# A conformer stage whose last depthwise-convolution tile moves to TensorE, with a new division of the taps among three engines

### Which function is being tuned?

```python
def conformer_conv_mixer(h, w_in, dw_w, dw_b, ln_g, ln_b, w_out):
    a, g, z = jnp.split(h @ w_in, 3, axis=-1)          # 1024 -> 3 x 1024
    y = a * jax.nn.sigmoid(g)
    y = depthwise_conv_centered(y, dw_w, dw_b)         # 31 taps per channel
    y = jax.nn.silu(layer_norm(y, ln_g, ln_b))
    return (y * jax.nn.silu(z)) @ w_out
# each layer: x = layer_norm(ALPHA * x + gate * mixer(h), ...), h = x * (1 + scale) + shift
```

### What was edited?

Tiles 0 to 6 are convolved as before, with 8 taps on VectorE, 10 on GpSimd (one new `tensor_mul`) and 13 on ScalarE. Tile 7 is convolved on TensorE: GpSimd builds 31 diagonal matrices of its taps with one `affine_select`, and 31 products with windows of `y` accumulate in PSUM; VectorE adds bias and pivot. Products z5, z6 and z7 come after the statistics of the second layer norm. The z sigmoids are made four tiles at a time (the second four as SiLU, in the layer norm's stage). GpSimd's `x1` tiles go between its tap products, its centring of half of the rows waits for the root, and 14 products whose result nobody reads come in the first layer norm's wait. Taps and edge are loaded ahead of the weights.

```diff
-    TAPS_ACT = 16
-    TAPS_DVE = CONF_KW - TAPS_ACT
+    TAPS_DVE, TAPS_POOL = 8, 10
+    FIRST_ACT = TAPS_DVE + TAPS_POOL
+    TAPS_ACT = CONF_KW - FIRST_ACT
-    SIGMOID_AFTER = 10
+    SIGMOID_AFTER = 8
-    for t in range(3):
+    for t in range(2):
         ORDER += [("z", t), ("ag", 4 + t)]
-    ORDER += [("half", 0), ("z", 3), ("ag", KT - 1)] + [("z", t) for t in range(4, KT)]
+    ORDER += [("z", 2), ("half", 0), ("ag", KT - 2), ("z", 3), ("ag", TAIL), ("z", 4), ("tail", 0)]
+    UNITS += range(U_Z + EARLY_GATES, U_OUT)
+    GATES_AFTER = (TAIL - 1, 2)
+    WARM_NORM = 14
-    Z_BANKS = (3, 4, 5, 7)
+    Z_BANKS = (3, 4)
+        diag = m.sb("diag", [P, CONF_KW, P])
-        y = m.sb("y", [P, 2, WIN])
+        y = m.sb("y", [P, 3, WIN])
+        def tap_product(engine, t, first, taps_n):
+
+            row = y[:, slot(t), first:first + OWN]
+            windows = bass.AP(row.tensor, row.offset, [row.ap[0], [1, OWN], [1, taps_n]])
+            return engine.tensor_mul(prod[:, t % 2, :, first:first + taps_n], windows,
+                                     taps[:, t, first:first + taps_n].unsqueeze(1).broadcast_to([P, OWN, taps_n]))
...
+        def keep_warm(times, bank):
+
+            for _ in range(times):
+                nc.tensor.matmul(ps[:, bank, 0:P], mean_w[:], mean_w[:], start=True, stop=True)
...
         average(ps[:, 6, 0:WIN], sq[:, KT - 1, :], False, True).then_inc(var_ready, 1)
+        keep_warm(WARM_NORM, 7)
...
+            elif kind == "tail":
+
+                pe.wait_ge(diag_done, 1)
+                pe.wait_ge(glu_done, KT)
+                pe.wait_ge(cpivoted, 1)
+                for k in range(CONF_KW):
+                    last = nc.tensor.matmul(ps[:, 6, 0:OWN], diag[:, k, :], y[:, slot(TAIL), k:k + OWN], start=k == 0,
+                                            stop=k == CONF_KW - 1)
+                last.then_inc(tail_ready, 1)
...
-        square(KT - 2)
-        deviation(KT - 1).then_inc(cshift_ready, 1)
-        square(KT - 1).then_inc(cvar_ready, 1)
+        square(TAIL - 1)
+        deviation(TAIL).then_inc(cshift_ready, 1)
+        square(TAIL).then_inc(cvar_ready, 1)
+        for t in range(EARLY_GATES, KT):
+            gate_product(t)
...
+            if kt == HALF:
+
+                act.wait_ge(z_ready, KT)
+                nc.scalar.activation(z_s[:, HALF:KT, :], z_half(1), ACT.Silu).then_inc(sigz_done, 1)
...
+        pool.wait_ge(const_in, 32)
+        nc.gpsimd.affine_select(out=diag[:], in_=taps[:, TAIL, :].unsqueeze(2).broadcast_to([P, CONF_KW, P]),
+                                compare_op=ALU.is_equal, fill=0.0, base=0, pattern=[[0, CONF_KW], [-1, P]],
+                                channel_multiplier=1).then_inc(diag_done, 1)
...
-        def centre_half(x, by, n, shifted, squared, done):
-
-            pool.wait_ge(shifted, 1)
-            pool.wait_ge(squared, 5)
+        def centre_half(x, by, n, root, done):
+
+            pool.wait_ge(root, 1)
...
-        for kt in range(KT):
-            nc.gpsimd.tensor_scalar(x1[:, kt, :], res[:, kt, CENTRE], cols[:, AGAIN, kt:kt + 1],
-                                    cols[:, ABIAS, kt:kt + 1], ALU.mult, ALU.add).then_inc(x1_done, 1)
-        for t in range(1, KT):
-            mask(t)
-        centre_half(conv, own_shift, OWN, cshift_done, csq_done, ccentred_pool)
+        for t in range(TAIL):
+            pool.wait_ge(glu_done, t + 1)
+            if t >= 2:
+
+                pool.wait_ge(conv_done, t - 1)
+            tap_product(nc.gpsimd, t, TAPS_DVE, TAPS_POOL).then_inc(pool_done, 1)
+            mask(t + 1)
+            if t < HALF:
+                for kt in (2 * t, 2 * t + 1):
+                    nc.gpsimd.tensor_scalar(x1[:, kt, :], res[:, kt, CENTRE], cols[:, AGAIN, kt:kt + 1],
+                                            cols[:, ABIAS, kt:kt + 1], ALU.mult, ALU.add).then_inc(x1_done, 1)
+        centre_half(conv, own_shift, OWN, cstd_done, ccentred_pool)
...
+            if ct + 1 == TAIL:
+                glu(TAIL)
...
-            if ct + 1 < KT:
+            tap_product(nc.vector, ct, 0, TAPS_DVE).then_inc(mult_done, 1)
+            if ct + 1 < TAIL:
                 glu(ct + 1)
...
+            dve.wait_ge(pool_done, ct + 1)
             nc.vector.tensor_reduce(conv[:, ct, :], prod[:, ct % 2, :, 0:terms], AX.X, ALU.add).then_inc(conv_done, 1)
...
-        gate_bank(0)
+        early_gates()
+        dve.wait_ge(tail_ready, 1)
+        nc.vector.scalar_tensor_tensor(out=conv[:, TAIL, :], in0=ps[:, 6, 0:OWN], scalar=vcol(V_DWB, TAIL),
+                                       in1=prod[:, 0, :, SLOT], op0=ALU.add, op1=ALU.add).then_inc(conv_done, 1)
```

More of the change, by code:

```diff
@@ L1020, in conformer @@
     N_UNITS = 5 * KT
+    TAIL = KT - 1
+    EARLY_GATES = HALF + 1
     ORDER = [("ag", t) for t in range(4)]
-    for t in range(3):
+    for t in range(2):
         ORDER += [("z", t), ("ag", 4 + t)]
-    ORDER += [("half", 0), ("z", 3), ("ag", KT - 1)] + [("z", t) for t in range(4, KT)]
+    ORDER += [("z", 2), ("half", 0), ("ag", KT - 2), ("z", 3), ("ag", TAIL), ("z", 4), ("tail", 0)]
     UNITS = list(range(U_AG))
     for kind, t in ORDER:
-        UNITS += {"ag": [U_AG + 2 * t, U_AG + 2 * t + 1], "z": [U_Z + t], "half": []}[kind]
+        UNITS += {"ag": [U_AG + 2 * t, U_AG + 2 * t + 1], "z": [U_Z + t], "half": [], "tail": []}[kind]
+    UNITS += range(U_Z + EARLY_GATES, U_OUT)
     UNITS += range(U_OUT, N_UNITS)
     at_unit = {u: n for n, u in enumerate(UNITS)}
-    GATES = {3: {8: 0}, 5: {8: 1}, 6: {1: 2, 5: 3, 8: 4}, 7: {2: 5, 6: 6, 10: 7}}
+    GATES_AFTER = (TAIL - 1, 2)
+    WARM_NORM = 14
     PIECES = [(0, 1), (1, 2), (2, 4), (4, 6), (6, 8)]
     PIECE_OF = [n for n, (a, b) in enumerate(PIECES) for _ in range(a, b)]
-    Z_BANKS = (3, 4, 5, 7)
+    Z_BANKS = (3, 4)
     FIN_ACT, FIN_POOL, FIN_DVE = (0, 1, 2, 4), (3, 5), (6, 7)
@@ L1045, in conformer @@
         sq = m.sb("sq", [P, KT, WIN])
-        h1 = m.sb("h1", [P, KT, WIN])
-        conv = m.sb("conv", [P, KT, OWN])
-        z_s = m.sb("z_s", [P, KT, OWN])
         half_sum = m.sb("half_sum", [P, WIN])
@@ L1055, in conformer @@
         rstd = m.sb("rstd", [P, WIN])
-        y = m.sb("y", [P, 2, WIN])
-        sig = m.sb("sig", [P, 2, WIN])
         taps = m.sb("taps", [P, KT, CONF_KW])
@@ L1064, in conformer @@
         keep.spare_prob = m.sb("spare_prob", [P, LT])
+        diag = m.sb("diag", [P, CONF_KW, P])
+        h1 = m.sb("h1", [P, KT, WIN])
+        conv = m.sb("conv", [P, KT, OWN])
+        z_s = m.sb("z_s", [P, KT, OWN])
+        y = m.sb("y", [P, 3, WIN])
+        sig = m.sb("sig", [P, 2, WIN])
         x1 = m.sb("x1", [P, KT, OWN])
@@ L1074, in conformer @@
         unit_in = [m.sem(f"unit_in{n}") for n in range(RING)]
-        set_done, col_done, x_scaled = m.sems("set_done col_done x_scaled")
+        set_done, col_done, x_scaled, diag_done, tail_ready = m.sems("set_done col_done x_scaled diag_done tail_ready")
         (o_ready, res_done, res_summed, half_ready, pivoted, dev_summed, shift_ready, sq_done, sq_summed, var_ready) = m.sems(
@@ L1079, in conformer @@
             "shift_done var_done std_done rstd_done centred centred_pool scaled h1_done x1_done")
-        c_ready, z_ready, sig_done, sig_masked, sigz_done, zs_done, glu_done, mult_done, prod_done, conv_done = m.sems(
-            "c_ready z_ready sig_done sig_masked sigz_done zs_done glu_done mult_done prod_done conv_done")
+        c_ready, z_ready, sig_done, sig_masked, sigz_done, zs_done, glu_done, mult_done, pool_done, prod_done, conv_done = m.sems(
+            "c_ready z_ready sig_done sig_masked sigz_done zs_done glu_done mult_done pool_done prod_done conv_done")
         (chalf_ready, slot_done, cpivoted, csq_done, cshift_ready, cvar_ready, cshift_done, cvar_done, cstd_done, crstd_done,
@@ L1103, in z_psum, with z_half, slot @@
         def z_psum(t):
-            at = t // len(Z_BANKS) * OWN
-            return ps[:, Z_BANKS[t % len(Z_BANKS)], at:at + OWN]
+            at = t % HALF * OWN
+            return ps[:, Z_BANKS[t // HALF], at:at + OWN]
+        def z_half(n):
+            return ps[:, Z_BANKS[n], 0:HALF * OWN].rearrange("p (t n) -> p t n", t=HALF)
+        def slot(t):
+            return t % 2 if t < TAIL else 2
         def vcol(base, kt):
             return vec[:, base + kt:base + kt + 1]
+        def tap_product(engine, t, first, taps_n):
[3 more added lines that the diff above has]
+                                     taps[:, t, first:first + taps_n].unsqueeze(1).broadcast_to([P, OWN, taps_n]))
         def final_tile(engine, kt):
@@ L1116, in on_sync @@
         sp.dma_start(xw[:], io["x_win"]).then_inc(xw_in, 16)
+        sp.dma_start(taps[:], io["taps"]).then_inc(const_in, 16)
+        sp.dma_start(edge[:], io["edge"]).then_inc(const_in, 16)
         for n, u in enumerate(UNITS):
@@ L1129, in on_sync @@
             sp.dma_start(unit[:, n % RING, :], io["w_f"][2 * HEADS + u]).then_inc(unit_in[n % RING], 16)
-            if n == U_AG:
```

(96 more changed lines are left out.)

### What does the profiler show before the change?

The page is one execution under the profiler, slowest core; times in us unless marked ns, Lnnn a source line. Parts: engine busy times, 40 slices in busy tenths (PEclk is TensorE's granted clock), DMA queues, the critical chain, the costliest instruction groups (busy, mean ns, idle before and its releaser), DMA issues.

```text
span 531.8 us, 7922 instructions; the slowest of 8 cores (519.8 to 531.8 us)
## 1 busy us (share of the span) xinstructions
PE 475.7 (89%) x3140; PEld 441.1 (83%) x3140; DVE 349.4 (66%) x452; ACT 257.8 (48%) x475; POOL 149.9 (28%) x108
## 2 busy tenths in 40 slices
PE   2388999998799999999999999999999969996293
PEld 2388989988789988988978988988989969996292
DVE  0336447368686657887876877874862545999944
ACT  2555653324643443463453463453465147888522
POOL 1666454005053201432402433402203124001113
PEclk9996778888688889999999999999999989999587
DMA  6897782035345112218313217111118977884001
GB/s 207 285 295 225 237 288 82 25 98 156 118 143 173 41 52 108 88 36 247 108 39 120 71 50 247 71 39 41 41 41 238 315 259 223 252 244 154 0 2 39
DMA packets 21205, 73.09 MB, mean 137 GB/s; under 512 B 2736, under 2 KB 4144, under 8 KB 21040
## 3 DMA queue, kind: packets, MB, share of 16 engines
q1 hardware_dynamic: 21168, 72.58, 43.1%
HBM read 72.05 MB, written 0.52 MB: 136 GB/s over the span
## 4 chain that ended last, share of the span: by engine, by line
PE 67%; DVE 11%; issue 7%; POOL 6%; DMA 4%; ACT 4%; SPq 0%; POOLq 0%; DVEq 0%; ACTq 0%
PE keep_ps L306 20%; PE keep_ps L297 16%; PE keep_ps L1149 13%; PE keep_ps L336 6%; PE keep_ps L314 4%; PE keep_ps L368 3%; DMA at_unit<-in_w_shift 3%; POOL at_straight L777 2%; PE keep_ps L357 2%; DVE cf_conv L1568 2%; DMA at_unit<-in_w_scale 2%; DVE at_prob L846 1%; POOL at_turned L777 1%; POOL at_prob L756 1%; DVE at_weight L840 1%
## 5 line engine op out<-in xcount | busy, mean ns | idle before, releaser
L306 PE MATMUL keep_ps<-at_wv_hi,at_h_hi 128*128 128x256 f32 x320 | 94.2, 294 | 0.0
L306 PE MATMUL keep_ps<-at_wv_lo,at_h_hi 128*128 128x256 f32 x320 | 93.0, 290 | 0.0
L306 PE MATMUL keep_ps<-at_wv_hi,at_h_lo 128*128 128x256 f32 x320 | 92.8, 290 | 0.0
L831 DVE TENSOR_REDUCE at_peak<-keep_ps 79x1 f32<-79x1280 f32 x32 | 47.5, 1486 | 48.3 <-PE keep_ps L336 48.3
L627 ACT ACTIVATE at_prob<-keep_ps,at_peak 79x1280 f32<-79x1280 f32 x28 | 37.2, 1327 | 82.9 <-DVE at_peak L831 46.3
L756 POOL TENSOR_SCALAR at_prob<-at_prob,at_weight 79x1280 f32<-79x1280 f32 x16 | 21.3, 1333 | 173.5 <-DVE at_weight L840 173.1
L306 PEld LDWEIGHTS keep_ps<-at_wv_hi,at_h_lo 128*128 128x128 f32 x320 | 64.9, 203 | 0.0
L306 PEld LDWEIGHTS keep_ps<-at_wv_hi,at_h_hi 128*128 128x128 f32 x320 | 64.2, 201 | 0.7
L306 PEld LDWEIGHTS keep_ps<-at_wv_lo,at_h_hi 128*128 128x128 f32 x320 | 64.2, 201 | 0.0
L1149 PE MATMUL keep_ps<-cf_h,cf_unit 128*128 128x158 f32 (+1 forms) x384 | 50.8, 296 | 4.1 <-ACT cf_h L1310 4.1
L297 PE MATMUL keep_ps<-at_h_hi,at_wk_hi 128*128 128x512 f32 (+1 forms) x192 | 52.8, 387 | 1.8 <-DVE at_h_lo L819 1.8
(11 more groups left out here) (189 smaller groups left out, 901.5 us busy)
## 6 DMA issues: line engine op xcount, KB each, us to landing
cf_unit<-in_w_f SPq DMA_DIRECT2D x40, 512.0 KB, 6.5
at_unit<-in_mod_t SPq DMA_DIRECT2D x32, 512.0 KB, 6.0
at_unit<-in_w_f SPq DMA_DIRECT2D x16, 512.0 KB, 3.8
st_xs<-in_x_t SPq DMA_DIRECT2D x8, 640.0 KB, 8.2
at_unit<-in_w_scale SPq DMA_DIRECT2D x8, 512.0 KB, 6.9
at_unit<-in_w_shift SPq DMA_DIRECT2D x8, 512.0 KB, 6.6
at_kv_raw<-in_w_k SPq DMA_DIRECT2D x8, 512.0 KB, 6.1
at_kv_raw<-in_w_v SPq DMA_DIRECT2D x8, 512.0 KB, 5.3
```

Source lines behind the costliest of these rows:

```text
L306: last = nc.tensor.matmul(out, h[:, kt, tok], w[:, kt // 4, cols], start=(kt == 0 and part == 0), stop=(kt == KT - 1 and part == 2))
L831: nc.vector.tensor_reduce(peak[0:QROWS, s:s + 1], ps[0:QROWS, bank:bank + 3, :].rearrange("p b n -> p (b n)")[:, 0:LT], AX.X, ALU.max, neg ...
```

### How long did it take before?

| | before |
|---|---|
| median of three runs | 528.63 us |
| the profiled execution | 533.58 us; span of its slowest core 531.8 us |
| spans of the eight cores | 519.8 to 531.8 us |
| PE (TensorE matmul) busy | 475.7 us, 89% |
| DVE (VectorE) busy | 349.4 us, 66% |
| ACT (ScalarE) busy | 257.8 us, 48% |
| POOL (GpSimd) busy | 149.9 us, 28% |
| first `ag` product begins | 434.04 us |
| first GLU product (`cf_y`) begins | 441.06 us |
| last convolution reduction begins | 493.68 us, takes 4.42 us |
| output projection begins | 503.88 us |

### What happened to the run time?

New time over old: 0.9647, so faster.

| | before | after |
|---|---|---|
| median | 528.74 us | 509.74 us |
| lowest and highest of four runs | 528.03 and 530.26 | 509.10 and 510.07 |
| ratio (95% interval) | 1 | 0.9647 (0.9623 to 0.967) |
| the profiled execution | 533.58 us | 510.05 us |
| span of its slowest core | 531.8 us | 508.3 us |

The profiled execution of before was disturbed on four cores during the attention (their clock was low for its first 200 us), so only differences from the start of the attention's last gate product (DVE line 999) to the end of the span are taken from it. That stretch is called the stage here; on the slowest core of before it begins at 414.1 us.

What follows compares the result with a forecast made beforehand. VectorE was taken to set the convolution's pace, with TensorE idling through the second layer norm. Terms -8.2 + 0.5 - 2 - 1 gave about -10.7 us, kept at -10: 518.5 us, range 515 to 523.5.

Steps and rivals of the forecast that it cites:

- the idle products in the first layer norm's wait: Ahead of the first `ag` product, which ran at a mean clock of 0.76: idle products there may give 1 us.
- VectorE sets the pace of the convolution, 6.5 us a tile, and 5.75 with eight taps: First GLU product to last reduction: eight VectorE taps cost 1.15 us instead of 2.15; seven tiles save 5.2 us.
- GpSimd's tap product hides behind the reduction, 3.4 us: Convolution tiles: GpSimd's 1,280 elements cost about 3.4 us, run beside VectorE's reduction and do not set the pace.
- The strongest way to the other side: Convolution: GpSimd's product takes 6.8 us and sets the pace, 7 to 8.4 us a tile, about 532 us; slower has 0.04.
- The tail on TensorE and the statistics behind it, 6.5 - 1.5 - 2 = 3 us: Eighth tile leaves VectorE, saving 6.5 us; TensorE's tail ends 1.5 us after the seventh reduction, statistics add about 2.
- The gate products in the second layer norm's wait give back 0.5 us: Second layer norm: three gate products take 5.4 us, against 4.9 from statistics to first gated tile; 0.5 us lost.
- A warm output projection, 2 us: Output projection's first 72 records took 10.85 us, would make 8.1; TensorE kept busy up to it brings some 2 us.

### Why was the prediction wrong in size?

The direction was right and the sum too small: 10 us forecast, 19.0 measured (528.74 to 509.74 us, ratio 0.9647). The stage, from the attention's last gate product to the end of the span, fell from 117.5 to 103.7 us on cores at full clock: 14 us, by the new order and division of work and by a TensorE that no longer starts cold. The other 5 us are a granted clock of 0.81, which two or more of the eight cores had through the convolution in most executions of the kernel before and none in the changed one.

**The step that failed: the idle products in the first layer norm's wait.** They were put down at 1 us, from a mean clock of 0.76 in the first `ag` product. With these 14 products alone added to the kernel before, it took 521.87 us instead of 530.87: 9.0 us, which is nearly half of the gain's size. They do two things. First, the first `ag` product runs at full clock (1.00, that is 2.4 GHz) instead of starting at 0.50 (1.2 GHz): the first sigmoid comes 24.5 us after the attention's last gate product where the unchanged kernel has 25.9 to 27.5. Second, and this is the larger part, they keep cores out of a longer slow stretch. Four profiled executions lack them (the kernel before twice, the changed kernel without them, the kernel before with the taps divided anew). All their 32 cores started cold; 24 then kept 1.00 through the convolution, and 8 came back to 1.00 for 6 to 13 us and then fell to 0.81 for the rest of it. In the four profiled executions of kernels that have them, none of 32 cores did. The mean clocks of the cores, on record for 79 executions, say the same: 54 of 63 without the idle products had at least one pair of cores (0-1, 2-3, 4-5 or 6-7) some 0.02 or more below the others, and one of 16 with them. In that one (568.72 us) and in seven of the 54 (541 us or more) some cores were at 0.79 to 0.87 over the whole span, more than the convolution alone explains. A core at 0.81 takes 126 us for the stage of the unchanged kernel instead of 117.5. As the slowest core counts, two such cores of eight are enough: the unchanged kernel took 523.5 to 525.1 us in the six executions without such a pair and 527.7 us or more in the other 36. Without the idle products the changed kernel took 523.0 us in its median instead of 509.9; the two of its 11 runs without such a pair took 511.7 and 513.1.

The reading behind the miss: the profiled execution of before had 1.00 on every core in the convolution and 0.81 on four cores in the attention. Its span is not the one that the median stands for, and the price of a cold start was read from the stretch that was cold, not from what the clock does afterwards. The page "TensorE: Matmul & The Clock Gate" of the Trainium skill, section "Seeing it yourself", tells of a peak-current limit with 13/16 of the clock, which is 0.8125; by that page, the 0.81 is this limit and not the gate. It says that the limit takes a whole die. The traces agree with the 0.81 but not with that: cores 4 and 5 had it while 6 and 7 of their die stood at 1.00. Why a start from a cold clock leads into it and one from a warm clock does not was not tried and stays open, and so does whether it is the warm clock or the load of the idle products itself that keeps it away.

**VectorE sets the pace of the convolution, 6.5 us a tile, and 5.75 with eight taps.** Right for the tile: it fell to 5.61 us (the product 1.26, the reduction 4.27). From the first GLU product to the end of the seventh reduction it gave 50.5 - 44.3 = 6.2 us where 5.2 were forecast. It was not said that TensorE becomes the pacemaker: in the trace after, the chain from the first `ag` product to the last statistics is TensorE's alone. The division by itself, with all eight tiles left on VectorE and TensorE's order left as it was, gave only 3 us on undisturbed cores (527.29 against 530.33 us, within the noise), because the fifth reduction waited 4.39 us for a mean behind an `ag` product; the change moves this mean ahead of it.

**GpSimd's tap product hides behind the reduction, 3.4 us.** Right: 2.89 us. The strongest way to the other side, GpSimd at 0.68 us for 128 elements, rested on a misread row: that batch of eight had stood still behind VectorE's 2.15 us product. In the changed kernel two of these tiles take 0.86 to 0.88 us, 0.43 to 0.44 each.

**The tail on TensorE and the statistics behind it, 6.5 - 1.5 - 2 = 3 us.** Right: the tail took 6.92 us (forecast 6.9), ended 1.8 us after the seventh reduction, and from that reduction's end to the layer norm's first step 7.5 us became 4.3.

**The gate products in the second layer norm's wait give back 0.5 us.** Right: the wait from the shift to the output projection went from 4.9 to 5.4 us.

**A warm output projection, 2 us.** Right to somewhat low: its first 72 records took 8.22 us instead of 9.6 to 11.2, and from its start to the end of the span it was 24.9 to 25.1 us instead of 26.7 to 28.4 (cores at 1.00 in the convolution).

On cores at full clock (core 0 of the unchanged kernel run again, against core 3 of the changed one) the terms come to 2.1 us up to the first sigmoid (idle products, and the centring that waits for the root; 1 forecast) + 9.3 up to the second layer norm (8.2 forecast) - 0.5 (0.5 forecast) + 2.9 behind it (2 forecast) = 13.8 us, against 10.7 forecast. The remaining 5 us of 19 are the cores at 0.81: 528.74 us is 4.8 above the 523.9 that the unchanged kernel took in the middle of its six executions without such a pair. The clocks behind the four runs of 528.74 us are not on record, so this rests on the 42 later ones. The attention, which might have been the other source, began its last gate product at 396.5 to 404.6 us in the unchanged kernel run again and at 398.1 to 404.6 us in the changed one.

### What carries over to other kernels?

Before pricing a change, look at the granted clock of every core, stage by stage, and in more than one execution: where the slowest of eight cores counts, a stretch that only some cores run slowly sets the time. A wait of TensorE of 4 us ahead of a long busy stretch cost far more here than its own cold products, and 14 products whose result nobody reads were worth 9 us of 530. When one engine is relieved, look for the next one's order of work: here a mean that stood one product too late cost VectorE 4.39 us until it was moved.

### What did the runs show of the hardware that was not expected?

- A third level of TensorE's clock, 0.81, neither 1.2 nor 2.4 GHz. Two or four of the eight cores fell to it 6 to 13 us after the clock had come back to 1.00 and held it to the end of a busy convolution, after a cold start (8 of 32 traced cores) and never after a warm one (0 of 32). Cores of one die can differ in it, but the two of a pair did not: in the 79 executions of the experiments and of the changed kernel the low mean clocks came as 101 whole pairs (0-1, 2-3, 4-5, 6-7) and never on one core of a pair alone.
- GpSimd stands still while VectorE multiplies two operands from SBUF, and not while VectorE reduces. In the kernel before, a mask product of 0.25 us took 2.07 us beside VectorE's 2.15 us product:

```profile
484.60 2.15 DVE L1555 TENSOR_TENSOR cf_prod<-cf_y,cf_taps 128x1920 f32<-128x1920 f32 x1
484.78 2.07 POOL L1410 TENSOR_TENSOR cf_sig<-cf_sig,cf_edge 128x30 f32<-128x30 f32 x1 [7.63 <-ACT cf_sig L1323]
```

In the kernel after, GpSimd's tap product takes 2.89 us beside the reduction and 3.82 us when it starts beside VectorE's 1.23 us product:

```profile
429.74 1.23 DVE L1127 TENSOR_TENSOR cf_prod<-cf_y,cf_taps 128x1024 f32<-128x1024 f32 x1
...
429.88 3.82 POOL L1127 TENSOR_TENSOR cf_prod<-cf_y,cf_taps 128x1280 f32<-128x1280 f32 x1 [0.58 <-DVE cf_y L1591]
```

The page "SBUF — State Buffer" of the Trainium skill, section "SBUF: two separate sides", has the rule: VectorE with two inputs from SBUF and GpSimd reading SBUF lock each other out for a whole instruction. The traces agree, with the numbers above.

- Building 31 diagonal matrices of 128 x 128 with one GpSimd `affine_select` took 3.72 us, in time in which GpSimd had nothing else to do.
